# Two-layer attention and expert kernel: output products among the pair weights, a logarithm for a reciprocal, and four moves at the layers' starts

## The chip, the cores and the metric

The kernel runs on one core of one Trainium2 chip. Its engines are TensorE (PE), VectorE (DVE), ScalarE (ACT), GpSimd (POOL) and SyncE (SP, which here only issues transfers); 16 DMA engines move data between HBM and the core's memories, SBUF and PSUM. The metric is the device time of one execution in microseconds, as a median of several.

## The reference

Two layers over 512 tokens of width 1024, all in float32. Both begin with a modulated norm; layer one has differential attention over 8 heads, layer two attention over three dilated groups of keys, whose keys and values come from one shared projection. In layer two each group gives an output and a log-sum, and the groups are mixed by a softmax over these:

```
w = softmax(stack(lses), axis=2)
o = einsum('bsgh,bsghd->bshd', w, stack(outs))
y = o.reshape(b, s, B_OUT_WIDTH) @ w_o
x = x + g_a * y
```

After the attention of each layer comes a norm, a routing to 2 of 32 experts per token, and the experts themselves, whose weights are 6 MB each:

```
h = modulate(rmsnorm(x, norm_ffn), sh_f, sc_f)
x = x + g_f * hier_moe(h, ...)
```

`modulate(h, shift, scale)` is `h * (1 + scale) + shift`, where shift, scale and the gates `g_a` and `g_f` are products of `silu(c)` with the modulation weights `ada_w`.

## The kernel before

Every engine has its own program, written out by hand, in order; semaphores order the engines. Weights arrive in blocks of 2 MB in six ring slots and two more places (XN, T). SP issues them in a fixed order, each when its slot's former block has been used. Tokens stand in chunks of 128 (`c`, four), the model width in tiles of 128 (`k`, eight).

*Start.* Four blocks of modulation weights come first, then the weights of the first projections, `kq 0,0` (two transfers of 1 MB, line 484), then the first values and further modulation blocks. POOL writes a small table of attention biases to DRAM and reads it back skewed, 2 MB in rows of 2 KB (line 569, on the software queue). TensorE reduces the modulation, transposes the normed tokens tile by tile (line 1646, four transposes a tile into one bank), and begins the projection units (line 1671). ScalarE scales each transposed tile into `ht3` (line 743), and counts it on `ht_ready`; a tile's bank is reused four tiles later. After the second unit TensorE needs the bias table (line 1741, eight products against a flip matrix).

*End of an expert phase, start of layer two.* Four last products add the last experts' rows; for each chunk VectorE adds two halves into X (line 1569), and mean and norm of earlier chunks stand between these additions (`mean_square`, `normalised`, lines 1041 to 1049). ScalarE squares each chunk (line 725) and takes the root (line 711). TensorE then transposes all eight tiles (line 1805); ScalarE scales them for keys and values (line 835), VectorE a second time for queries (line 1197, `q_ht`). Then come twelve value units (line 1833), each eight products with a two-instruction float32 form.

*End of layer two's attention.* `stats` turns maxima and sums of the groups; VectorE forms `e0`, `e1` (ScalarE takes their exponential, line 901), `za = e0*sm0 + e1*sm1`, its reciprocal (line 1276), and multiplies both by it (lines 1277, 1278), which is counted on `share`. Between these, evictions of the last two attention steps stand on both engines (`step_probs`, `step_out`). TensorE forms the row of the gate `g_a` (line 1950) once ScalarE has evicted the last step, runs three filler products (line 1953), waits for `share`, and then spreads the weights over the head pairs: for each pair `hp` two products from the 8 rows of `share` (line 1961). VectorE weights the two outputs of the pair by them and adds (lines 1283 to 1285, `o_t`). A pair's banks serve the pair after next too.

*Output projection of layer two.* When all four pairs are done, TensorE runs eight units (line 1975), two halves of each chunk, four products each, one per pair. VectorE multiplies each by the gate row and adds it to X (lines 1295, 1296, `y_added`), with norms of finished chunks between. Ahead of the seventh unit stand the early transposes of chunks 0 and 1 for the routing (line 1634), which wait for `y_added` 6 and the second norm. POOL multiplies the identity by each gate (`gate_diag`, line 581) and, from the first `y_added` on, clears the rows that the experts will add to (lines 604, 577).

*Routing and experts.* VectorE picks experts and slots, POOL gathers the first tokens (line 622), and the blocks' products begin. SP's sixth weight block of the phase waits for this first gather; the earlier ones are loaded during the attention.

Of the kernel before, what the change touches and what calls it, by code (L numbers as in the profile page):

```python
# [15 lines left out]
P = 128  # L16
# [207 lines left out]
def program(nc, t, const, masks, buckets, out):  # L224
    with ExitStack() as ctx:
# [327 lines left out]
        def _(pool):  # L553
# [13 lines left out]
            pool.wait_ge(fb_out, 16)  # L567
            hankel = bass.AP(fb_d.tensor, 0, [[1, P], [FALL, H], [1, S]])
            pool.dma_start(V[:, 0:H * S].rearrange("p (h s) -> p h s", h=H), hankel).then_inc(hank_in, 16)

            for l in range(LAYERS):
# [29 lines left out]
                pool.wait_ge(*s["gate_pe"](1))  # L601
                gate_diag(ga_diag[l], mods[l][:, 40:48])
# [74 lines left out]
        def _(act):  # L677
# [26 lines left out]
            for l in range(LAYERS):  # L704
# [11 lines left out]

                for c in range(TC):
# [16 lines left out]
                if l == 0:  # L734
# [96 lines left out]
                else:  # L831
# [70 lines left out]
                    step_probs(15)  # L902
                    step_out(15)
# [101 lines left out]
        def _(dve):  # L1005
# [28 lines left out]
            for l in range(LAYERS):  # L1034
# [60 lines left out]
                if l == 0:  # L1095
# [4 lines left out]
                    scales(scl, 0, mod[:, 8:16], colV[:, V_NA:V_NA + KC]).then_inc(mod_ready, 1)  # L1100

# [92 lines left out]
                else:  # L1194
# [370 lines left out]
                for c in range(TC):  # L1565
# [19 lines left out]
        def _(pe):  # L1585
# [39 lines left out]
            for l in range(LAYERS):  # L1625
                s, o = sm[l], ov[l]

                def early_turns():
                    pe.wait_ge(*s["y_added"](6))
# [8 lines left out]
                if l == 0:  # L1638
                    pe.wait_ge(*s["xn_ready"](TC))
                    for k in range(KC):  # L1640
                        if k >= 4:
                            pe.wait_ge(*s["ht_ready"](k - 3))
# [6 lines left out]
                    def unit(n):  # L1649
# [16 lines left out]
                        for k, (rows, cols) in enumerate(parts):  # L1666
                            if n == 0:
                                pe.wait_ge(*s["ht_ready"](k + 1))
# [129 lines left out]
                else:  # L1798
                    pe.wait_ge(*s["xn_ready"](TC))
                    for k in range(KC):  # L1800
                        if k >= 4:
                            pe.wait_ge(*s["ht_ready"](k - 3))
                            pe.wait_ge(q_ht, k - 3)
# [430 lines left out]
```

## Time and profile before

| | us |
|---|---|
| median of 3 runs | 1914.36 |
| lowest, highest | 1911.95, 1917.93 |
| profiled execution: time | 1914.19 |
| profiled execution: span, first to last instruction | 1912.4 |

The profile shows one execution. It gives each engine's busy time, groups of instructions by line, the chain of work that ended last (followed back from the last instruction to what released it), and the clock that was granted to TensorE as a share of 2.4 GHz: 0.50 is 1.2 GHz. TensorE was busy 1744.9 us of the span (91%), VectorE 549.9, ScalarE 415.2 and POOL 116.2. PEld is TensorE's loading of the stationary operand, which overlaps its products.

### The profile page before, as it was taken

How to read it: one execution, taken by the hardware profiler on the slowest of the kernel's cores; microseconds unless marked ns; L12 is line 12 of the kernel's file. 1: busy time of each engine (PE TensorE's matmuls, PEld its weight loads, DVE VectorE, ACT ScalarE, POOL GpSimd, SP SyncE). 2: the span in 40 equal slices, each digit the busy share in tenths (PEclk: the TensorE clock that was granted, in tenths of full speed). 3: DMA queues.
4: the chain of work that ended last, by engine and by line, in shares of the span. 5: the costliest groups of instructions: out<-in, count | busy, mean ns of one | idle time of the engine just before them, and what ended most of it. 6: DMA issues, size and time to landing. Idle time of an engine off the chain costs nothing.

```text
span 1912.4 us, 17111 instructions
## 1 busy us (share of the span) xinstructions
PE 1744.9 (91%) x6504; PEld 784.6 (41%) x6504; DVE 549.9 (29%) x1215; ACT 415.2 (22%) x1025; POOL 116.2 (6%) x123
## 2 busy tenths in 40 slices
PE   5999998999989889989798999988999998988897
PEld 2455555443433333333344455543433333333332
DVE  1576554341111011111676122235501111101113
ACT  3233444311111011111400234441311111111110
POOL 1000001010000000000000000001000000000000
PEclk9999998999999999999899999998999999999998
DMA  9981523289999999999766021122499999999995
GB/s 347 337 300 62 203 89 136 120 323 378 410 410 409 409 408 404 391 400 394 260 220 220 0 88 45 45 88 91 193 409 410 409 410 408 407 405 404 395 399 232
DMA packets 186872, 548.26 MB, mean 287 GB/s; under 512 B 12346, under 2 KB 49707, under 8 KB 185759
## 3 DMA queue, kind: packets, MB, share of 16 engines
q1 hardware_dynamic: 153536, 492.85, 66.4%
q0 software_dynamic: 15840, 36.64, 5.2%
q10 hardware_dynamic: 17406, 17.59, 2.9%
q8 instruction: 56, 0.92, 0.2%
q14 instruction: 34, 0.27, 0.0%
HBM read 536.66 MB, written 34.63 MB: 299 GB/s over the span
## 4 chain that ended last, share of the span: by engine, by line
PE 62%; DMA 22%; SPq 9%; DVE 4%; issue 2%; ACT 1%; DVEq 0%
PE psum L2096 17%; DMA ring<-in_moe_w_up_dram 15%; PE psum L1863 9%; PE psum L1671 9%; SPq L447 8%; PE psum L2129 6%; DMA XN<-in_moe_w_up_dram 4%; PE psum L1833 3%; PE psum L1726 3%; PE psum L1975 2%; DMA XN<-in_moe_w_gate_dram 1%; DVE W L1069 1%; DMA ring<-in_a_w_qkv_dram 1%; PE psum L1700 1%; PE psum L1846 1%
## 5 line engine op out<-in xcount | busy, mean ns | idle before, releaser
L2096 PE MATMUL psum<-ring,V 128*64 128x512 f32 (+1 forms) x1648 | 503.9, 628 | 74.5 <-DMA ring<-in_moe_w_up_dram 46.0
L2096 PEld LDWEIGHTS psum<-ring,V 128*64 128x64 f32 (+1 forms) x1648 | 176.2, 154 | 350.1 <-issue 343.6
L2129 PE MATMUL psum<-ring,V 128*64 128x512 f32 (+1 forms) x832 | 226.8, 600 | 5.4 <-issue 2.4
L964 ACT ACTIVATE V<-psum,modall,scls 128x128 f32<-128x128 f32 x312 | 117.2, 456 | 493.2 <-PE psum L2074 493.2
L2096 PE MATMUL psum<-XN,V 128*64 128x512 f32 (+1 forms) x288 | 137.4, 633 | 5.8 <-DMA ring<-in_moe_w_up_dram 3.5
L1069 DVE SCALAR_TENSOR_TENSOR W<-ring,cact,W 128x512 f32<-128x512 f32 (+1 forms) x224 | 138.5, 618 | 7.7
L1474 DVE TENSOR_TENSOR V<-V,psum 128x512 f32<-128x512 f32 x40 | 27.5, 688 | 379.5 <-PE psum L2096 379.5
L1490 DVE SCALAR_TENSOR_TENSOR HT<-psum,slot_gate,W 128x512 f32<-128x512 f32 x80 | 60.1, 751 | 259.2 <-PE psum L2129 259.2
L2129 PEld LDWEIGHTS psum<-ring,V 128*64 128x64 f32 (+1 forms) x832 | 72.5, 144 | 106.8 <-issue 106.8
L1671 PE MATMUL psum<-HT,ring 128*128 128x512 f32 x256 | 115.5, 597 | 0.4 <-DMA ring<-in_a_w_qkv_dram 0.4
L973 ACT ACTIVATE V<-psum 128x512 f32<-128x512 f32 x40 | 23.9, 597 | 378.3 <-PE psum L2096 378.3
L1480 DVE COPY V<-psum 128x512 f32<-128x512 f32 x40 | 27.7, 692 | 259.8 <-PE psum L2107 259.8
L627 POOL DMA_INDIRECT expert_rows<-HT,dst x38 | 38.3, 1008 | 884.4 <-DVE HT L1490 884.4
L1863 PE MATMUL psum<-HT,ring 128*128 128x512 f32 x192 | 89.7, 612 | 0.0
L1863 PE MATMUL psum<-ring 128*128 128x512 f32 x192 | 87.0, 596 | 0.0
L1671 PEld LDWEIGHTS psum<-HT,ring 128*128 128x128 f32 x256 | 47.5, 190 | 55.8 <-issue 54.8
L2096 PEld LDWEIGHTS psum<-XN,V 128*64 128x64 f32 (+1 forms) x288 | 45.4, 163 | 49.5 <-issue 49.5
L2074 PEld LDWEIGHTS psum<-C,V 128*128 128x128 f32 x320 | 36.2, 141 | 55.5 <-issue 55.5
L1671 PE MATMUL psum<-ring,HT 128*128 128x512 f32 x128 | 57.3, 597 | 0.0
L1833 PE MATMUL psum<-ring 128*128 128x512 f32 x128 | 56.9, 597 | 0.0
L1223 DVE SCALAR_TENSOR_TENSOR ring<-psum,colV,W 128x512 f32<-128x512 f32 x24 | 23.8, 990 | 113.4 <-ACT W L856 113.4
L1863 PEld LDWEIGHTS psum<-HT,ring 128*128 128x128 f32 x192 | 36.6, 195 | 44.6 <-issue 44.2
(301 smaller groups left out, 1743.5 us busy)
## 6 DMA issues: line engine op xcount, KB each, us to landing
ring<-in_moe_w_gate_dram SPq DMA_DIRECT2D x52, 2048.0 KB, 23.9
ring<-in_moe_w_down_dram SPq DMA_DIRECT2D x52, 2048.0 KB, 24.9
ring<-in_moe_w_up_dram SPq DMA_DIRECT2D x51, 2048.0 KB, 24.4
ring<-in_ada_w_dram SPq DMA_DIRECT2D x16, 2048.0 KB, 15.6
XN<-in_moe_w_gate_dram SPq DMA_DIRECT2D x9, 2048.0 KB, 24.8
XN<-in_moe_w_up_dram SPq DMA_DIRECT2D x9, 2048.0 KB, 26.0
ring<-in_ada_w_dram ACTq DMA_DIRECT2D x16, 1024.0 KB, 5.2
XN<-in_moe_w_down_dram SPq DMA_DIRECT2D x7, 2048.0 KB, 25.7
```

The costliest lines, as they stand in the source:

```text
L447: sp.dma_start(slot3(n, k), src).then_inc(w_in[SLOT[n]], 16)
L627: pool.indirect_dma_start(ys_d[l], bass.IndirectOffsetOnAxis(ap=rows, axis=0), HT[:, b * D:(b + 1) * D], None, bounds_check=last_row, oob_ ...
L964: ins = act.activation(V[:, 2 * D + b * D + k * P:2 * D + b * D + (k + 1) * P], bank[0][:, q * P:(q + 1) * P], ACT.Identity, bias=mod[:, 2 ...
L1069: ins = dve.scalar_tensor_tensor(acc, w[:, k, :], cact[:, k:k + 1], acc, ALU.mult, ALU.add)
L1490: dve.scalar_tensor_tensor(HT[:, to], bank[6 + hf], slot_gate[:, COLS[p]:COLS[p] + 1], gf_row[:, hf * HALF:(hf + 1) * HALF], ALU.mult, ALU ...
L1671: ins = pe.matmul(bank[n % 2], rows, cols, start=(k == 0), stop=(k == KC - 1))
L1726: ins = pe.matmul(bank[WO_BANKS[0][u]], OT0[k][:, c * P:(c + 1) * P], w3[:, k, :], start=(k == 0), stop=(k == KC - 1))
L1833: ins = pe.matmul(bank[u % 4], rows, slot3(n)[:, k, :], start=(k == 0), stop=(k == KC - 1))
L1863: ins = pe.matmul(bank[n % 2], w[:, k, (hp % 2) * P:(hp % 2 + 1) * P], (HTQ if kind else ht3)[:, k, :], start=(k == 0), stop=(k == KC - 1))
L1975: ins = pe.matmul(bank[WO_BANKS[1][u]], ht3[:, k, c * P:(c + 1) * P], w3[:, k, hf * HALF:(hf + 1) * HALF], start=(k == 0), stop=(k == 3))
L2096: ins = pe.matmul(bank[2 + 2 * i + b][half * w:(half + 1) * w, :], V[:, col:col + w], slot3(x)[:, k, :], start=(k == 0), stop=(k == KC - 1))
L2129: ins = pe.matmul(bank[6 + hf][half * w:(half + 1) * w, :], V[:, col:col + w], slot3(x, 4)[:, k, hf * HALF:(hf + 1) * HALF], start=(k == 0 ...
```

## The change

- *Bias rows later:* POOL waits for the weights of the first projections before it reads the bias table back.
- *Scaling split:* in layer one ScalarE scales the even tiles and VectorE the odd ones (counted on `q_ht`; layer two's counts of it start behind these four).
- *Root table:* at the start of layer two ScalarE takes a root of a constant, so that its table is there.
- *Additions ahead of norms:* at the end of layer one VectorE adds all chunks before it norms the first.
- *First value unit between transposes:* in layer two the eight products of value unit 0 stand between and behind the transposes, two tiles after theirs.
- *Inverse by logarithm:* ScalarE forms `exp(-ln(za))` in the reciprocal's place; `za + zb` moves ahead of VectorE's last eviction.
- *POOL's second gate diagonal* of layer two waits until all four pairs are weighted.
- *Output products while pairs are weighted:* units 0 to 3 accumulate pair by pair, in banks 2, 3, 6 and 7, between the weight rows of the later pairs; units 4 to 7 follow. The early transposes wait for `y_added` 5 in place of 6.

```diff
@@ gpsimd
             pool.wait_ge(fb_out, 16)
+            arrived(pool, AT["kq", 0, 0])
...
                 pool.wait_ge(*s["gate_pe"](1))
+                if l == 1:
+                    pool.wait_ge(o_t, 4)
                 gate_diag(ga_diag[l], mods[l][:, 40:48])
@@ scalar
+                if l == 1:
+                    act.activation(small[:, 44:45], C[:, C_32:C_32 + 1], ACT.Sqrt)
                 for c in range(TC):
...
-                    for k in range(KC):
+                    for k in range(0, KC, 2):
                         act.wait_ge(*s["xt_pe"](k + 1))
                         act.activation(ht3[:, k, :], bank[2 + k % 4], ACT.Identity,
-                                       bias=mod[:, k:k + 1], scale=scl[:, 0, k:k + 1]).then_inc(s["ht_ready"].sem, 1)
+                                       bias=mod[:, k:k + 1], scale=scl[:, 0, k:k + 1]).then_inc(s["ht_ready"].sem, 2)
...
                     step_probs(15)
+                    act.wait_ge(w_arg, 2)
+                    act.activation(HT[0:H, 3072:3584], HT[0:H, 3072:3584], ACT.Ln).then_inc(w_exp, 1)
+                    act.wait_ge(w_exp, 2)
+                    act.activation(HT[0:H, 3072:3584], HT[0:H, 3072:3584], ACT.Exp, scale=-1.0).then_inc(w_exp, 1)
                     step_out(15)
@@ vector
+                    dve.wait_ge(mod_ready, 1)
+                    for k in range(1, KC, 2):
+                        dve.wait_ge(*s["xt_pe"](k + 1))
+                        dve.tensor_scalar(ht3[:, k, :], bank[2 + k % 4], scl[:, 0, k:k + 1], mod[:, k:k + 1], ALU.mult, ALU.add).then_inc(q_ht, 1)
...
+                    dve.tensor_tensor(za, za, zb, ALU.add).then_inc(w_arg, 1)
                     step_probs(15)
-                    step(dve.tensor_tensor(za, za, zb, ALU.add))
-                    step(dve.reciprocal(za, za))
+                    dve.wait_ge(w_exp, 3)
...
-                    if l == 0:
-                        n1 = sm[1]
-                        if c >= 1:
-                            mean_square(n1["ss_ready"], n1["rms_arg"], c - 1)
+                    if l == 0 and c >= 2:
+                        mean_square(sm[1]["ss_ready"], sm[1]["rms_arg"], c - 2)
+                if l == 0:
+                    n1 = sm[1]
+                    for c in range(TC):
                         if c >= 2:
-                            normalised(n1["rms_root"], n1["xn_ready"], c - 2)
-                if l == 0:
-                    mean_square(n1["ss_ready"], n1["rms_arg"], TC - 1)
-                    for c in range(TC - 2, TC):
+                            mean_square(n1["ss_ready"], n1["rms_arg"], c)
                         normalised(n1["rms_root"], n1["xn_ready"], c)
@@ tensor
-                    pe.wait_ge(*s["y_added"](6))
+                    pe.wait_ge(*s["y_added"](6 if l == 0 else 5))
...
+                    def first_value(k):
+                        if k == 0:
+                            arrived(pe, AT["v", 1, 0])
+                        pe.wait_ge(*s["ht_ready"](k + 1))
+                        ins = pe.matmul(bank[0], ht3[:, k, 0:P], slot3(AT["v", 1, 0])[:, k, :], start=(k == 0), stop=(k == KC - 1))
+                        if k == KC - 1:
+                            ins.then_inc(s["proj_pe"].sem, 1)
...
                         ins.then_inc(s["xt_pe"].sem, 1)
+                        if k >= 2:
+                            first_value(k - 2)
+                    for k in (KC - 2, KC - 1):
+                        first_value(k)
...
-                    for u in range(GROUPS * TC):
+                    for u in range(1, GROUPS * TC):
...
-                    for hp in range(4):
-                        if hp >= 2:
-                            pe.wait_ge(o_t, hp - 1)
+                    def weight_rows(hp):
                         for i in range(2):
                             ins = pe.matmul(bank[(4, 0)[hp % 2] + i], W[0:H, 2560 + hp * P:2560 + (hp + 1) * P],
                                             HT[0:H, 2048 + S * i:2048 + S * (i + 1)], start=True, stop=True)
                         ins.then_inc(share_pe, 1)
...
+                    weight_rows(0)
+                    weight_rows(1)
+                    pe.wait_ge(o_t, 1)
+                    weight_rows(2)
                     arrived(pe, AT["wo", 1, 0])
+                    pe.wait_ge(*s["gate_row"](2))
+                    for k in range(4):
+                        pe.wait_ge(o_t, k + 1)
+                        for u in range(4):
+                            out_part(u, range(k, k + 1))
+                        if k == 0:
+                            pe.wait_ge(o_t, 2)
+                            weight_rows(3)
+                    for u in range(4, 2 * TC):
                         if u == 6:
                             early_turns()
-                        if u >= 4:
-                            pe.wait_ge(*s["y_added"]((1, 2, 5, 6)[u - 4]))
...
+                        if u >= 6:
+                            pe.wait_ge(*s["y_added"](u - 1))
+                        out_part(u, range(4))
...
-WO_BANKS = ((0, 1, 6, 2, 3, 4, 0, 1), (0, 1, 2, 3, 0, 1, 0, 1))
+WO_BANKS = ((0, 1, 6, 2, 3, 4, 0, 1), (2, 3, 6, 7, 0, 1, 0, 1))
```

`out_part(u, ks)` runs the products of unit `u` for the pairs `ks` into its bank and counts the unit when the last pair is done.

## Rows read from the trace of the kernel before

**Rows 1.** Two stages: PE, PEld, DVE, ACT, POOL busy; clock; DMA share; GB/s.

```profile
46.90:280.00 233.10, 233.05 (x813) 120.55 (x814) 147.08 (x331) 83.95 (x237) 0.00 (x0) 1.00 0.57 205
...
1382.50:1876.00 493.50, 450.56 (x1708) 179.86 (x1708) 56.12 (x80) 71.71 (x177) 37.38 (x37) 0.97 1.02 404
```

**Rows 2.** Waits of SP's own queue, 1350 to 1400 us: us, times, longest.

```profile
SPq L447 <- DMA V<-xn_scratch,tok: 12.6, 1, 12.6
```

**Rows 3.** Timeline from 30 us: start, duration, instruction, idle time ahead and releaser.

```profile
41.17 5.36 PE L1646 MATMUL psum<-C,XN 128*128 128x128 f32 x32
...
41.90 5.94 ACT L743 ACTIVATE HT<-psum,modall,scls 128x512 f32<-128x512 f32 x8 [2.27 <-PE psum L1646]
...
46.95 8.85 PE L1671 MATMUL psum<-HT,ring 128*128 128x512 f32 x20 [0.43 <-DMA ring<-in_a_w_qkv_dram]
```

**Rows 4.** DMA queues from 35.67 to 41 us: packets, MB, share.

```profile
q0 software_dynamic: 310, 1.27, 63.8%
q1 hardware_dynamic: 723, 0.73, 42.9%
```

**Rows 5.** Stretch from 42 to 45 us, columns as in Rows 1.

```profile
42.00:45.00 3.00, 3.00 (x16) 3.00 (x15) 0.00 (x0) 2.90 (x4) 0.00 (x0) 0.50 1.05 368
```

**Rows 6.** Line 569, the bias table's transfer: time to landing.

```profile
DMA to landing us min/median/max: 14.1/14.1/14.1
```

**Rows 7.** Timeline of the layer boundary, columns as in Rows 3.

```profile
930.81 2.60 DVE L1569 TENSOR_TENSOR X<-X,psum 128x512 f32<-128x512 f32 x4 [1.53 <-PE psum L2200]
...
934.61 1.28 ACT L711 ACT_TABLE_LOAD   x1
...
935.91 0.20 ACT L711 ACTIVATE small<-small 128x1 f32<-128x1 f32 x1
...
940.65 0.75 DVE L1049 TENSOR_SCALAR XN<-X,small 128x1024 f32<-128x1024 f32 x1
...
941.46 6.11 PE L1805 MATMUL psum<-C,XN 128*128 128x128 f32 x32 [10.73 <-DVE XN L1049]
...
943.43 6.38 DVE L1197 TENSOR_SCALAR ring<-psum,scls,modall 128x512 f32<-128x512 f32 x8 [2.02 <-ACT HT L835]
```

**Rows 8.** Busy time and granted clock from 941 to 946 us.

```profile
941.00:946.00 5.00, 4.54 (x22) 4.54 (x22) 2.85 (x5) 4.15 (x5) 0.00 (x0) 0.50 1.07 352
```

**Rows 9.** Timeline from 1290 us, VectorE and POOL, columns as in Rows 3.

```profile
1293.13 0.69 DVE L1230 COPY W<-psum 128x512 f32<-128x512 f32 x1 [0.45 <-DVE HT L1273]
...
1294.45 3.34 DVE L1276 RECIPROCAL HT<-HT 8x512 f32<-8x512 f32 x1
...
1298.36 1.90 POOL L581 TENSOR_TENSOR T<-C,modall 128x1024 f32<-128x1024 f32 x1 [5.78 <-PE psum L1950]
1298.43 2.37 DVE L1278 TENSOR_TENSOR HT<-HT 8x512 f32<-8x512 f32 x1
```

**Rows 10.** Chain that ended last: start, duration, engine, tile, line.

```profile
1298.27 2.58 PE psum L1953 x6
...
1300.86 1.99 PE psum L1961 x4
...
1304.94 7.21 PE psum L1961 x8
...
1314.24 22.96 PE psum L1975 x48
...
1338.70 1.97 PE psum L1634 x16
```

**Rows 11.** Busy time and granted clock of three stretches from 1302 us.

```profile
1302.00:1304.00 2.00, 2.00 (x6) 0.75 (x5) 1.12 (x2) 0.00 (x0) 0.00 (x0) 1.00 0.00 0
1304.00:1306.00 2.00, 1.61 (x4) 0.54 (x3) 1.97 (x4) 0.00 (x0) 0.00 (x0) 0.70 0.00 0
...
1318.00:1320.00 2.00, 2.00 (x6) 0.86 (x5) 0.00 (x0) 0.00 (x0) 0.00 (x0) 0.89 0.00 0
```

**Rows 12.** Groups by line from 1300.5 to 1348 us: busy, mean ns.

```profile
L1295 DVE TENSOR_TENSOR W<-psum,T 128x512 f32<-128x512 f32 x8 | 5.5, 692 | 19.2 <-PE psum L1975 19.2
```

More of the change, by code:

```diff
@@ L1638, in _, with turned_in @@
                 if l == 0:
+                    def turned_in(k):
+                        if k % 2:
+                            pe.wait_ge(q_ht, k // 2 + 1)
+                        else:
+                            pe.wait_ge(*s["ht_ready"](k + 1))
                     pe.wait_ge(*s["xn_ready"](TC))
@@ L1641, in _ @@
                         if k >= 4:
-                            pe.wait_ge(*s["ht_ready"](k - 3))
+                            turned_in(k - 4)
                         elif k < 2:
@@ L1667, in unit @@
                             if n == 0:
-                                pe.wait_ge(*s["ht_ready"](k + 1))
+                                turned_in(k)
                             if k == 2 and n - 1 in TILE_OF:
@@ L1802, in _ @@
                             pe.wait_ge(*s["ht_ready"](k - 3))
-                            pe.wait_ge(q_ht, k - 3)
+                            pe.wait_ge(q_ht, k - 3 + KC // 2)
                         for c in range(TC):
@@ L1806, in _ @@
                         ins.then_inc(s["xt_pe"].sem, 1)
+                        if k >= 2:
+                            first_value(k - 2)
+                    for k in (KC - 2, KC - 1):
+                        first_value(k)
                     def half_reduce(u):
                         if u == 0:
-                            pe.wait_ge(q_ht, KC)
+                            pe.wait_ge(q_ht, KC + KC // 2)
                         if u >= 1:
@@ L1853, in tile @@
                         if n == 1:
-                            pe.wait_ge(q_ht, KC)
+                            pe.wait_ge(q_ht, KC + KC // 2)
                         if n >= 2:
@@ L1956, in _ @@
                         pe.wait_ge(*turned[hd](N_STEPS))
-                    for hp in range(4):
-                        if hp >= 2:
-                            pe.wait_ge(o_t, hp - 1)
+                    w3 = slot3(AT["wo", 1, 0], 4)
+                    def weight_rows(hp):
                         for i in range(2):
@@ L1963, in _, with out_part @@
                         ins.then_inc(share_pe, 1)
-                    pe.wait_ge(o_t, 4)
-                    arrived(pe, AT["wo", 1, 0])
-                    w3 = slot3(AT["wo", 1, 0], 4)
-                    for u in range(2 * TC):
-                        hf, c = out_unit(1, u)
+                    def out_part(u, ks):
+                        hf, c = out_unit(1, u)
+                        for k in ks:
+                            ins = pe.matmul(bank[WO_BANKS[1][u]], ht3[:, k, c * P:(c + 1) * P], w3[:, k, hf * HALF:(hf + 1) * HALF],
+                                            start=(k == 0), stop=(k == 3))
+                        if ks[-1] == 3:
+                            ins.then_inc(s["wo_pe"].sem, 1)
+                    weight_rows(0)
+                    weight_rows(1)
+                    pe.wait_ge(o_t, 1)
+                    weight_rows(2)
+                    arrived(pe, AT["wo", 1, 0])
+                    pe.wait_ge(*s["gate_row"](2))
[7 more added lines that the diff above has]
+                    for u in range(4, 2 * TC):
                         if u == 6:
                             early_turns()
-                        if u >= 4:
-                            pe.wait_ge(*s["y_added"]((1, 2, 5, 6)[u - 4]))
-                        for k in range(4):
-                            ins = pe.matmul(bank[WO_BANKS[1][u]], ht3[:, k, c * P:(c + 1) * P], w3[:, k, hf * HALF:(hf + 1) * HALF],
-                                            start=(k == 0), stop=(k == 3))
-                        ins.then_inc(s["wo_pe"].sem, 1)
+                        if u >= 6:
+                            pe.wait_ge(*s["y_added"](u - 1))
+                        out_part(u, range(4))
                 def stay_warm(n):
```

3 lines of the change are left out of this document (1 added, 2 removed).

## The prediction

> **What bounds the kernel now.** I read the span by stages first: the busy times of each engine in long stretches [rows 1]. From 46.9 to 280 us TensorE is busy 233.05 of 233.10 us, and the other attention and projection stages look alike: there time is TensorE's, and a stage that begins earlier ends earlier. In the expert phases the DMA share is 1.02 (1382.5 to 1876 us): there the weights' stream sets the pace. That stream cannot run ahead, because the sync engine issues the sixth weight block only after the first gather has landed, and the gather waits for the routing [rows 2]. So a microsecond saved ahead of a gather moves the whole stream and the end by a microsecond; one saved inside the stream is worth nothing. All edits lie ahead of one of the two gathers. The rest is read stretch by stretch: the chain of work that ended last, then the timeline, and for TensorE the granted clock.
>
> The profiled execution took 1914.19 us (span 1912.4 and 1.8 around it), 0.17 under the median of 1914.36. The sum is made against 1914.2; a median may lie 0.2 higher.
>
> **Start: bias rows later, scaling split.** The first projection began at 46.95 after TensorE had waited 0.43 us for its weights [rows 3]. While these were on their way the software queue, which then carried the bias table's 2 MB, moved 1.27 MB from 35.67 to 41 us, and the weights' queue 0.73 of the 2.1 MB that the first projection needs [rows 4]. Without the table these need 5.4 us at the 0.375 MB a us that both queues moved, and land at about 41.1. But the transposes ahead of the projection start at 41.17 and end at 46.53 [rows 3], and what stands ahead of them doesn't wait for the transfer that is moved. So 0.4 us is gained, not 5.6.
>
> Does the split move the transposes' end? ScalarE scales one tile in 0.74 us (5.94 for 8) [rows 3]. But the clock granted from 42 to 45 us is 0.50, so 1.2 GHz [rows 5], and there TensorE is slower than that. As an estimate, a transpose of 128 columns takes a quarter of the 0.43 us that 512 columns need below: 0.11 us at 2.4 GHz, 0.22 at 1.2, a tile of four 0.88. Three us at half the clock are 14 transposes, the other 18 take 2.0 us, together 5.0 of the 5.36 measured. So ScalarE is hardly the bound, and VectorE's help saves next to nothing; at the full clock throughout the transposes would need 3.6, and 1.7 more be gained. I take -0.4; bounds -2.1 and 0.
>
> The price: the table (14.1 us from issue to landing while it shared the engines [rows 6]) leaves at 41.2 and lands near 55.3, and the table products follow the first two projections, 14.7 us of 16 instructions of 0.43 us each and one small product, so near 61. It has some 6 us of cover, given by these two; each us that it lands later than that costs one. The new wait stands on POOL, where behind it only work of the layer's end is queued. The other weights share the engines with the table later instead of earlier, and by 58 us the same bytes have moved.
>
> **Layer boundary: additions ahead of norms, root table early.** VectorE's two additions per chunk take 1.30 us (2.60 for four), and the first root waited for a table load of 1.28 us at 934.61 [rows 7]. In the new order VectorE adds four chunks from 930.8 to 936.2 with one small operation between, ScalarE squares and roots without a load, then the four norms follow from 936.4, 0.95 each (0.75 [rows 7] and a reciprocal), with 0.4 for a root before the third and again before the fourth: 941.0 instead of 941.4. -0.5; at most the load's 1.28, at worst 0.3 for the roots that now queue behind.
>
> The Trainium skill (ScalarE: Activation LUTs, What ACT_TABLE_LOAD costs) puts a drain of 1.38 us behind each load of 1.28. By that the preload would be worth 1.38 more and the sum would come to 1908.0; the rows have the root 0.02 us behind the load's end (935.91), so the drain doesn't count here.
>
> **First value unit between transposes.** The eight products of the first unit, two instructions of 0.43 us each, now run between transposes. In the trace the transposes (6.11 us) look paced by VectorE (6.38 for 8) [rows 7], which promises up to 2.4 us: 6.1 less the 3.6 that they need at 2.4 GHz. But TensorE had been idle for 10.7 us, and the clock stood at 0.50 to 946 [rows 7, 8]: 20 transposes at 0.22 and 12 at 0.11 make 5.8 us, so TensorE was about as late as VectorE. Interleaved, products that ran at 2.4 GHz behind the transposes run at 1.2 among them. Until the clock rises either order does the same work, then either needs the rest. I take 0; bounds -2.4 (the clock rises at once) and +1.2 (it rises 2.5 us later).
>
> **Tail of the pair weighting: inverse and POOL.** The reciprocal of 3.34 us goes, and the second gate diagonal no longer runs against the last product (2.37 us [rows 9], where an addition of 512 columns takes 0.69 [rows 12]). But the chain doesn't pass there: it goes through three filler products from 1298.27 to 1300.85, and the weight rows follow at 1300.86 [rows 10]. `share` came at 1300.80 [rows 9], and TensorE would not have taken it earlier. The logarithm and exponential replace it on ScalarE (an estimate of 0.7 us each, from 0.74 for 512 columns [rows 3]), ahead of `step_out(15)`, which waits later for TensorE anyway. The addition `za+zb` (0.7) now stands before VectorE's last eviction and delays it, and so the last values, the gate and the fillers: by 0.3, since VectorE waited 0.45 there [rows 9]. So +0.3; bounds 0 and +0.7. The POOL work moved behind `o_t` 4 has the output products as cover (2 us of VectorE idle there); what follows it on POOL, the clearing of rows, waits for the first addition anyway.
>
> **Output products between weight rows.** P is the start of the weight rows (1300.86). One instruction takes 0.43 us at 2.4 GHz (2.58 for six) [rows 10], a weight-row pair or an output unit's quarter of four or two of them. Before: two pairs to P+3.7, `o_t` 1 at P+4.1, then two pairs in 7.21 us, `o_t` 4 and the eight units from P+13.4 to P+46.7, with a wait for y_added 6 before the early transposes (P+37.8) [rows 10]. The clock is part of that: full at 1302 to 1304, it fell at 1304.8 (mean 0.70) while TensorE was busy with 8-row products, and rose at 1318.4 (mean 0.89), 4.2 us after the first 128-row product [rows 10, 11].
>
> After, with the fall at the same place: the third pair at 1.2 GHz from P+4.1 to P+7.6; the first quarter of four units, five instructions in the 4.2 us until the clock rises at P+11.8, three more to P+13.1; the fourth pair to P+14.9; two quarters to P+21.7 (`o_t` 3 and 4 long there); then units 0 to 3 end at P+22.6 to P+25.2 and units 4 and 5 at P+28.6 and P+32.0. Next late is VectorE: five units at 1.45 (two additions of 0.69 [rows 12] and the gaps), two norms at 1.2 (0.75 [rows 7], their mean, root and reciprocal) and about 1.1 of the table load that no longer hides, 10.8 us from unit 0's end: the second chunk is normed at P+33.6. Early transposes 1.97, two units 6.88: P+42.5 against P+46.7. So -4.2. Without any fall the same sum gives P+38.9, -7.8; with the clock rising only behind the fourth pair, +0.9. The waits for the output weights and for the gate row, which the new order puts ahead of the first quarter, fell long before.
>
> Sum: -0.4 - 0.5 + 0 + 0.3 - 4.2 = -4.8, 1909.4 us.
>
> **Rivals.** (1) The clock holds. 128-row products now stand among the 8-row ones, and no slow stretch follows: 1914.2 - 0.6 - 7.8 = 1905.8. For it: these products begin at P+5.8, before only at P+13.4. Against: the clock fell at P+3.9, earlier than either. Chance 0.25. The Trainium skill (TensorE: Matmul & The Clock Gate, Why this matters for your kernels) asks for a TensorE without idle gaps to keep its full clock; by that this rival wins, since the new order has hardly a gap. The row speaks against it: busy 2.00 of 2.00 us from 1302 to 1304 [rows 11], it lost the clock all the same.
> (2) The clock rises late: the fourth pair, 8 rows again, stands among the output products and puts the rise behind it. Then the output stage gains nothing: 1914.2 - 0.6 + 0.9 = 1914.5. Chance 0.12.
> (3) Slower: the mixed stretch never earns the full clock, and all four interleaved quarters and the fourth pair run at 1.2 GHz. Each us at 1.2 GHz past P+11.8 costs half a us, so the 4.8 gained are spent when it lasts to P+21.4; through unit 3 it costs 13.3: 1922.7. Against: output products alone raised the clock in 4.2 us. Chance 0.07.
> (4) The start gains its bound (clock at full in the transposes): 1.7 more, 1907.7; chance 0.1, and the forecast keeps 0.46.
>
> **How the numbers follow.** About 0.3%, 5.7 us, can be told from no change. The forecast (0.46) has a range of its own from 1907 to 1912, and some 0.14 of it lies below 1908.6; with rival 1 (0.24 of its 0.25) and most of rival 4 (0.07) faster gets 0.45. The rest of the forecast, rival 2 and what is left of rivals 1 and 4 make 0.48 for the same. Rival 3 is the 0.07 for slower. The range from 1904.5 to 1914.0 takes in the forecast, rival 4 and most of rival 1; it leaves out rival 3, half of rival 2 (0.06) and the low end of rival 1 (0.05), 0.18 together.
>
> **What would show it.** The first projection starts near 46.5 with no DMA wait, the table products without one near 61. The first transposes of layer two start 0.5 us earlier against the layer's last row product, without a table load ahead, and the second value unit begins where it did. `share` comes some 4 us ahead of the weight rows, behind the fillers still. In the output stage the clock's row shows a fall near P+4 and a rise near P+12; no fall means rival 1, a rise after P+18 rival 2. The interval from the first weight row to the last output unit falls from 46.7 to 42.5. I'm wrong if the fillers don't stand between `share` and the weight rows, or if the expert stream doesn't move with the gather.

## The result and the profile after

| | before | after |
|---|---|---|
| median of 5 runs each, us | 1915.69 (1911.95 to 1917.93) | 1902.81 (1902.14 to 1905.55) |
| ratio, 95% interval | | 0.9938 (0.9923 to 0.9952) |
| profiled execution: time, span | 1914.19, 1912.4 | 1902.81, 1901.0 |

A second set of 8 runs of the changed kernel (e4, below) had a median of 1905.93 and a ratio of 0.9945 (0.9928 to 0.9963). So the change made the kernel faster by 0.55 to 0.62%, where 0.25% was predicted. The first set's median lies below the predicted range of 1904.5 to 1914.0, the second's inside it. Both spans can be cut at the same instructions, from the timelines; the last column is the forecast's for that stretch, and P is the start of the first weight row of the pair weighting (1300.86 before, 1296.73 after):

| stretch, us | before | after | difference | forecast |
|---|---|---|---|---|
| to the first projection | 46.95 | 43.08 | -3.9 | -0.4 |
| to the first addition at layer one's end | 883.86 | 883.44 | -0.4 | 0 |
| to layer two's first transpose | 10.65 | 9.84 | -0.8 | -0.5 |
| to the first key product | 105.66 | 106.51 | +0.9 | 0 |
| to the first weight row (P) | 253.74 | 253.86 | +0.1 | +0.3 |
| to the last output product | 46.67 | 42.53 | -4.1 | -4.2 |
| to the first expert product | 37.22 | 37.97 | +0.7 | 0 |
| to the landing of the last weights | 491.31 | 490.50 | -0.8 | 0 |
| to the end | 36.34 | 33.27 | -3.1 | 0 |

Two stretches make the miss: the start and the tail, the last row. The timeline of after at the start, TensorE's fourth modulation block, transposes and first projection, and POOL's read of the table; columns as in [rows 3], with which the lines are to be compared:

```profile
35.41 1.92 PE L1629 MATMUL psum<-ring,W 128*32 128x512 f32 x16
...
39.55 3.69 PE L1663 MATMUL psum<-C,XN 128*128 128x128 f32 x32
43.08 8.75 PE L1688 MATMUL psum<-HT,ring 128*128 128x512 f32 x20
...
41.52 0.92 POOL L570 DMA_DIRECT2D V<-bias_scratch  x1 [14.00 <-DMA ring<-in_a_w_qkv_dram]
```

The last line is the new wait at work: the table leaves once the weights have landed, at 41.5 (41.1 was worked out). The projection waits for nothing, and the transposes take 3.69 us where they took 5.36. The stretch from 35 to 48 us, columns as in [rows 1], shows why: the clock is full (1.00).

```profile
35.00:48.00 13.00, 12.65 (x81) 8.51 (x81) 3.88 (x8) 5.16 (x7) 0.92 (x1) 1.00 1.07 374
```

In before the fourth block's products and a window over them show what came ahead of [rows 5]: 1.68 us without work, then the clock at 1.2 GHz.

```profile
35.67 3.28 PE L1618 MATMUL psum<-ring,W 128*32 128x512 f32 x16 [1.68 <-DMA ring<-in_ada_w_dram]
```

```profile
36.00:38.00 2.00, 2.00 (x12) 0.40 (x8) 0.00 (x0) 0.00 (x0) 0.00 (x0) 0.50 1.10 372
```

The layer boundary of after, for [rows 7]: six additions in a row, no table load ahead of the root, and the transposes 9.84 us behind the first addition instead of 10.65.

```profile
926.52 3.93 DVE L1582 TENSOR_TENSOR X<-X,psum 128x512 f32<-128x512 f32 x6 [1.53 <-PE psum L2241]
...
930.67 0.20 ACT L714 ACTIVATE small<-small 128x1 f32<-128x1 f32 x1 [0.36 <-DVE small L1050]
...
936.36 2.82 PE L1830 MATMUL psum<-C,XN 128*128 128x128 f32 x12 [9.52 <-DVE XN L1058]
```

The tail of the pair weighting: the last factor of `share` ends at 1291.93, and the weight rows start 4.8 us later, behind the gate and the six filler instructions, as foreseen. VectorE's and TensorE's timelines of after:

```profile
1291.26 0.67 DVE L1291 TENSOR_TENSOR HT<-HT 8x512 f32<-8x512 f32 x1
...
1292.27 1.96 PE L1977 MATMUL psum<-T,C 128*128 128x512 f32 x4 [1.26 <-ACT XN L886]
1294.06 2.74 PE L1980 MATMUL psum<-C 128*128 128x512 f32 x6
1296.73 1.55 PE L1988 MATMUL psum<-HT,W 8*128 8x512 f32 x3
```

The output stage: the chain of after, for [rows 10], and the windows at the low clock and behind it, for [rows 11].

```profile
1296.80 1.92 PE psum L1988 x4
...
1300.82 3.78 PE psum L1988 x4
1304.59 5.04 PE psum L1995 x8
1309.64 1.91 PE psum L1988 x4
1311.55 7.94 PE psum L1995 x18
...
1319.58 0.70 DVE W L1308
...
1330.46 1.94 PE psum L1645 x16
1332.40 6.88 PE psum L1995 x16
```

```profile
1301.00:1307.00 6.00, 6.00 (x7) 2.15 (x8) 3.62 (x6) 0.00 (x0) 0.00 (x0) 0.50 0.01 3
1308.00:1312.00 4.00, 4.00 (x9) 1.34 (x8) 0.41 (x1) 0.00 (x0) 0.00 (x0) 1.00 0.00 0
```

The clock was low from about P+4 to P+10.6, and from 1301 to 1307 us TensorE was busy for 6.00 of 6.00 us at the low clock. Unit 0 was done at P+22.8, the early transposes began at P+33.7, and the stage ended at P+42.5. One reading of the prediction is set right by the timelines: the clock fell not among busy products but in or next to the wait of 0.39 us for the first weighted pair (the first line is before, where it fell at 1304.8, the second after):

```profile
1304.94 7.19 PE L1961 MATMUL psum<-HT,W 8*128 8x512 f32 x8 [0.39 <-DVE HT L1285]
```

```profile
1300.82 3.78 PE L1988 MATMUL psum<-HT,W 8*128 8x512 f32 x4 [0.39 <-DVE HT L1298]
```

### The profile page after: what moved, and what is told of

Read it like the earlier page. It is cut to its first block, busy times and chain, and to the rows that moved or that the text cites. A ratio compares the mean times of both kernels' runs of the same rounds, so it can differ in the third digit from the quotient of the medians.

```text
span 1901.0 us, 17119 instructions
## 1 busy us (share of the span) xinstructions
PE 1736.3 (91%) x6504; PEld 780.1 (41%) x6504; DVE 547.8 (29%) x1218; ACT 414.4 (22%) x1024; POOL 115.6 (6%) x123
## 4 chain that ended last, share of the span: by engine, by line
PE 65%; DMA 21%; SPq 6%; DVE 5%; issue 2%; ACT 1%; ACTq 0%; DVEq 0%
PE psum L2137 19%; DMA ring<-in_moe_w_up_dram 14%; PE psum L1890 9%; PE psum L1688 9%; PE psum L2170 7%; SPq L447 6%; DMA XN<-in_moe_w_up_dram 4%; PE psum L1743 3%; PE psum L1860 3%; DVE W L1078 1%; DMA XN<-in_moe_w_gate_dram 1%; PE psum L2115 1%; PE psum L1717 1%; PE psum L1617 1%; PE psum L1995 1%
## 5 line engine op out<-in xcount | busy, mean ns | idle before, releaser
L2137 PE MATMUL psum<-XN,V 128*64 128x512 f32 (+1 forms) x288 | 130.7, 607 | 5.4 <-DMA ring<-in_moe_w_up_dram 3.2
L2115 PEld LDWEIGHTS psum<-C,V 128*128 128x128 f32 x320 | 36.3, 141 | 54.7 <-issue 54.7
```

The source lines that it names most:

```text
L2115: ins = pe.transpose(to[:, q * P:(q + 1) * P], V[:, b * D + k * P:b * D + (k + 1) * P], ident)
L2137: ins = pe.matmul(bank[2 + 2 * i + b][half * w:(half + 1) * w, :], V[:, col:col + w], slot3(x)[:, k, :], start=(k == 0), stop=(k == KC - 1))
```

## The experiments

All are held against runs of the kernel before on the same chip (medians 1913.3 to 1914.8). Behind "Measured" stand the ratio to these with its 95% interval and the median in us. Executions of one kernel spread by 1.5 to 16 us, so intervals are some +-3 us, and the traces carry most of the weight.

**Start.** e1: before, with both edits of the start alone.

> The kernel before with the two edits of the start alone (bias rows later, scaling split). Theory A (transfer): before, the table's transfer left at 32.16 us and ran beside the fourth modulation block; TensorE stood idle 1.68 us for that block, lost its clock, and needed 3.28 us for its 16 products (after: 1.92) and 5.36 for the transposes (after: 3.69). By A no wait for that block is left, the transposes take 3.7, the first projection starts at 43.2 and the time falls by 3.7 us against the kernel before. Theory B (split): only the transposes' 1.7 us are from an edit, the rest is chance: the start lies between 43 and 45.5. Theory C (chance): the start is near 46.5 in some executions of either kernel; the time falls by 0.4. On the tail (from the landing of the last weights to the end, 36.5 before, 33.4 after): if an edit of layer two shortens it, it is 36.5 here; if it is chance, it can be anything from 33 to 37.

Measured: 0.9973 (0.9955 to 0.9990), 1909.04. The first projection starts at 44.66, without a wait for its weights, inside theory B's span; but the transposes take 5.36 us at a low clock, with the split as without it, so theory A's 3.7 didn't come. The tail is 36.51.

e2: after, with the table early.

```diff
-            arrived(pool, AT["kq", 0, 0])
```

> The changed kernel with the bias table read as early as before; the scaling split stays. Theory A (transfer): TensorE waits again 1 to 2 us for the fourth modulation block, which lands near 35.7, its 16 products take 2.5 to 3.3 us, and the first projection starts at 45.5 to 47, with a wait for its weights; 2.5 to 3.7 us slower than the changed kernel. Theory B (split): the transposes stay at 3.7 us and the start at 43 to 44, no later. Theory C (chance): no wait over 0.5 us for the block, the start anywhere between 43 and 46.

Measured: 0.9975 (0.9956 to 0.9993), 1910.92. The first projection starts at 47.24, behind 1.07 us of waiting for its weights; TensorE waited 1.52 us for the fourth block, lost its clock and took 3.39 us for it. These are theory A's numbers to within 0.2 us, but e3 and e5 take its reason away.

e3: after, with ScalarE scaling all eight tiles.

```diff
-                    for k in range(0, KC, 2):
+                    for k in range(KC):
```

> The changed kernel with ScalarE scaling all eight tiles again; the table stays late. Theory A (transfer): no wait for the fourth block, clock at full through the transposes, which ScalarE now paces with 0.74 us a tile: the first projection starts near 44 and its first unit ends 0.5 to 1.2 us later than in the changed kernel; that is all that the split is worth. Theory B (split): the transposes take 5.4 us again and the start lies at 45 or later, 1.7 us or more lost.

Measured: 0.9934 (0.9912 to 0.9956), 1902.48. The start is at 43.10, and the transposes take 4.23 us instead of 3.69: the split is worth 0.5 us. TensorE waited 1.36 us for the fourth block, though the table was late, and kept its clock. So the table isn't what holds that block back.

e4: after once more.

> The changed kernel once more, for a second trace. If the start's gain is an edit's, the first projection starts again within 0.5 us of 43.2 and TensorE's clock is full from 30 us on. If the tail's 33.4 us from the last weights to the end are an edit's, they come again within 0.5; if they are chance, they differ by 1 us or more, and the times with them.

Measured: 0.9945 (0.9928 to 0.9963), 1905.93. The start is at 42.84 and the tail takes 33.53: both come again.

e5: after, with the table behind the fourth block.

```diff
-            arrived(pool, AT["kq", 0, 0])
+            arrived(pool, AT["mod", 0, 3])
```

> The changed kernel, but the bias table is read back as soon as the fourth modulation block has landed (near 35.2 us), not after the first projection's weights. Theory A1 (landing): what sets the start with an early table is the landing of the first projection's weights, whatever the clock does: the 2.1 MB of these and the table's 2 MB share the engines from 35.2 on, 4.1 MB at 0.375 MB a us make 10.9 us, so the first projection starts at 45 to 46.5 with a wait of 1 to 4 us for its weights. Theory A2 (clock): the start is set by TensorE, which without a table beside the fourth block keeps its clock: 42.8 to 44.7 as in the changed kernel, without a wait for weights.

Measured: 0.9950 (0.9934 to 0.9967), 1905.65. The start is at 42.79, without a wait. That is A2's number, and A1's arithmetic failed. The queues from 36 to 39.5 us (packets, MB, share) tell why: the table, issued at 35.38, moved nothing there, and everything that moved was the weights'.

```profile
q1 hardware_dynamic: 1196, 1.22, 110.2%
```

In before the table was issued at 32.16, moved nothing until 36, and then took the larger part (40 to 42 us). Both queues moved the same number of packets, but a packet of the table holds some 4 KB and one of the weights 1 KB:

```profile
q0 software_dynamic: 147, 0.60, 80.2%
q1 hardware_dynamic: 149, 0.15, 23.6%
```

So its first bytes move 4 to 5 us behind its issue, and the fourth block (35.67) has landed by then. What it delays is the first projection's weights, not the block.

e10: before, with two fillers ahead of the fourth block.

```diff
+                if i == 3:
+                    for _ in range(2):
+                        pe.matmul(bank[3], ones, C[:, 0:512], start=True, stop=True)
```

> The kernel before, with two filler products (1.7 us) where TensorE waits 1.7 us for the fourth modulation block; the output does not depend on them. The table stays early. Theory (both bounds lie near 47): the clock now holds from 34 to 40 us and the transposes end at 43 to 45, but the first projection still starts at 46.5 to 47.5, now behind a wait of 2 to 4 us for its weights, which the table keeps back; no gain. Rival (TensorE's clock alone sets the start): it starts at 43 to 45.

Measured: 0.9997 (0.9981 to 1.0013), 1915.11. The clock holds for the fourth block, the transposes end at 44.53, and the projection starts at 46.56 all the same, as by the theory:

```profile
46.56 2.07 PE L1674 MATMUL psum<-HT,ring 128*128 128x512 f32 x2 [2.03 <-DMA ring<-in_a_w_qkv_dram]
```

e13 and e16: before, unchanged.

> The kernel before once more, for a second trace. Theory (landing): the early table keeps the first projection's weights back, so the first projection starts at 46.5 to 47.3 us again, whether or not TensorE loses its clock ahead of it. The tail: if its 36.3 us belong to the kernel before they come again within 0.5; if the clock there is chance, 33 to 37.

> The kernel before, a third trace. As for the second: by the theory (landing) the first projection starts at 46.5 to 47.3 us; a start below 46 would speak against it. The tail is between 33 and 37 us if the clock there is chance, 36.3 if it belongs to the kernel.

Measured (1912.97 and 1915.02, one run each): the same kernel, with other clocks, has the same start (the first line is e13, the second e16):

```profile
46.80 1.70 PE L1671 MATMUL psum<-HT,ring 128*128 128x512 f32 x2 [2.30 <-DMA ring<-in_a_w_qkv_dram]
```

```profile
47.25 1.22 PE L1671 MATMUL psum<-HT,ring 128*128 128x512 f32 x1 [3.22 <-DMA ring<-in_a_w_qkv_dram]
```

Neither waited for the fourth block. The 0.43 us of waiting in [rows 3] was one execution's, in which TensorE came late by chance; elsewhere it waits 1.1 to 3.2 us for the weights.

e14: before, with the table's wait alone.

> The kernel before with one edit of the change alone: the bias table waits for the first projection's weights. Theory (landing): this wait alone gives the start's gain; the first projection starts at 42.2 to 46 us, by how TensorE's clock stands in the transposes, without a wait for its weights, and the time falls by 2 to 4 us against before. Rival (the split is needed too): 46 or later.

Measured: 0.9980 (0.9966 to 0.9994), 1910.98. The start is at 43.01, without a wait, so this edit alone gives the start's gain.

Over all traces:

| table | first projection starts at | by what |
|---|---|---|
| early (before, e2, e9, e10, e13, e16) | 46.95, 47.24, 46.81, 46.56, 46.80, 47.25 | landing of its weights, six of six |
| late (after, e1, e3 to e8, e11, e12, e14, e15) | 43.08, 44.66, 43.10, 42.84, 42.79, 43.87, 42.59, 42.92, 42.20, 45.94, 43.01, 43.50 | end of the transposes, twelve of twelve |

The late starts differ by TensorE's clock: 44.66 and 43.87 have a fall in the transposes (5.36 us), 45.94 has one in the fourth block too, and the others have none. The medians are 46.9 and 43.05, a difference of -3.8.

**Output stage.** e6: after, with the old order.

```diff
-                    weight_rows(0)
-                    weight_rows(1)
...
+                    for hp in range(4):
+                        if hp >= 2:
+                            pe.wait_ge(o_t, hp - 1)
+                        weight_rows(hp)
+                    pe.wait_ge(o_t, 4)
```

> The changed kernel with layer two's output products in the order of before (all pairs' weight rows, then eight units, the old banks, early transposes behind y_added 6). Theory (order of the output products): from the first weight row to the last output unit 46.7 us again in place of 42.5, with the clock's rise at P+17.5 in place of P+10.6; the time rises by 4.2 against the changed kernel. Rival (the clock did it by chance): 42.5 to 46.7, whichever; no constant loss. The start is as in the changed kernel, 42.8 to 44.7.

Measured: 0.9963 (0.9943 to 0.9983), 1907.89; from P to the end of the last unit it is 46.76 us. Over all traces the old order took 46.67 to 46.76 (eight), the new one 42.53 to 42.68 (five) and 44.14 once (e12), where the clock stayed low to P+13.9:

```profile
1298.20:1307.00 8.80, 8.74 (x10) 3.34 (x11) 3.87 (x7) 0.00 (x0) 0.00 (x0) 0.50 0.01 2
```

e7: after, without the fillers.

```diff
-                    for _ in range(3):
-                        pe.matmul(bank[5], ones, C[:, 0:512], start=True, stop=True)
```

> The changed kernel without the three filler products (six instructions) between the gate row and the weight rows; the output does not depend on them. Theory (fillers bound): the share is there 5 us before the weight rows, so they start 2.6 us earlier, and the output stage keeps its 42.5: 2.6 us faster than the changed kernel. Rival (the fillers keep the clock): with them gone the clock falls earlier, by as much as P moves, and rises no earlier relative to the first output products: the stage grows to 43.5 to 45, and 0 to 1.5 us are left.

Measured: 0.9945 (0.9928 to 0.9962), 1904.17, no gain that can be told. The weight rows follow the gate's start after 3.36 us instead of 4.46. The gate's products, which stand ahead of the place of the fillers, happened to run at the low clock (3.42 us instead of 1.96), as in e4 and e5, where the rows follow after 6.15. So without the fillers the rows come 2.8 us sooner than in these two, as the theory says; but the stage takes 44.30: the clock falls at the same distance from P and stays low for 10 us. This is inside the rival's range; e12 had such a long fall with the fillers, so one trace doesn't show that their absence caused it.

```profile
1300.50:1310.00 9.50, 9.50 (x11) 3.68 (x12) 3.81 (x6) 0.00 (x0) 0.00 (x0) 0.50 0.01 2
```

e8: after, with the first quarter ahead of the third pair.

```diff
-                    pe.wait_ge(o_t, 1)
-                    weight_rows(2)
...
-                        if k == 0:
-                            pe.wait_ge(o_t, 2)
-                            weight_rows(3)
+                        if k < 2:
+                            weight_rows(k + 2)
```

> The changed kernel with the first quarter of the output units 0 to 3 ahead of the third pair's weight rows, not behind it, and the second quarter ahead of nothing but the fourth pair's. Theory (8-row products lose the clock, 128-row products keep it): 128-row products now follow 3.7 us after the first weight row, the clock keeps to 1.00 or falls for at most 3 us, and unit 0 is done at P+20 to P+21 in place of P+22.8: the stage takes 39.5 to 41. Rival (the fall comes whatever stands there): the clock falls at P+4 for 6 to 7 us as in the changed kernel, and unit 0 is done at P+22 to P+24.

Measured: 0.9948 (0.9932 to 0.9964), 1903.82; the stage takes 41.11 us, and unit 0 is done at P+21.3. The clock falls near P+4 again but rises near P+7:

```profile
1301.00:1305.00 4.00, 3.58 (x5) 1.71 (x6) 2.16 (x4) 0.00 (x0) 0.00 (x0) 0.57 0.02 4
1305.30:1309.30 4.00, 4.00 (x10) 1.40 (x9) 0.74 (x2) 0.00 (x0) 0.00 (x0) 1.00 0.00 0
```

Each theory is half right: the fall comes all the same, but lasts 3 to 4 us instead of 6 to 7 (so too in e11 and e15).

**Layer boundary and value unit.** e12: after, with the old order of additions and norms, without the early root, and with the first value unit behind the transposes.

> The changed kernel with the additions and norms at the end of layer one in their old order, without the early root, and with the first value unit behind all transposes. Theory (these edits give nothing that is seen): from the first projection's start to the first transposes of layer two 892.5 to 894.5 us, the range that the kernels with either order have shown, and 105.7 to 106.2 from there to layer two's first key product, against 105.9 to 107.5 with the new order. Rival (0.5 us gained as predicted): the transposes start 0.5 us later against the last row product's end than in the changed kernel, above 10.0 us behind it.

Measured: 1902.43 (one run). It is 10.66 us from the first addition to the first transpose, against 9.82 to 9.84 in every kernel with the new order (ten) and 10.65 to 10.67 in every one with the old: -0.8, whatever the clock, so the theory that nothing is seen fails. How much of it is the order and how much the early root was not separated. The distance from the last row product, by which the rival was put, spreads from 7.5 to 11.4 and tells nothing. The first value unit leaves its bank 12.9 us behind the first transpose, 12.9 to 13.2 in the other kernels with the old order, 13.0 to 13.6 in eight with the new and 12.1 and 12.3 in two (e6, e15): +0.4 mostly. The clock decides: it rose 3.1 and 3.5 us behind the first transpose in e6 and e15, and 5.0 to 6.0 in the eight; with the old order it rose at 3.3 to 5.3. At like clocks the new order is no slower: 12.1 and 12.3 stand against 12.9 in e12 and e14, where it rose at 3.3 and 3.4. Whether it makes the clock rise later, the runs don't show.

**Tail.** e9: before, with three fillers where TensorE waits for the last weights of a layer.

```diff
+                        if i and p == NB - 1:
+                            for _ in range(3):
+                                pe.matmul(bank[0], ones, C[:, 0:512], start=True, stop=True)
```

> The kernel before, with three filler products (2.6 us at the full clock) in each layer's last expert phase, where TensorE waits 3 to 4 us for the last weights; the output does not depend on them. Theory (the clock): in every trace so far TensorE waits 3.1 to 4.0 us there, and the tail behind it takes 36.3 to 36.5 us where the clock then stood low for 6 us and once more for 4, and 33.0 to 33.6 where it stood low for 4 us or not at all; the edits don't reach there. With the wait filled the clock holds, the tail takes 32.5 to 33.5 us without any edit of the change, and layer one's last 32 gate and up products take 6.9 to 7.2 us in place of 8.78; 2 to 5 us faster than before. Rival (an edit of the change shortens the tail): the tail stays at 36.3 us here.

Measured: 0.9988 (0.9969 to 1.0006), 1914.18; the trace has 32.98 us of tail and 7.09 for the 32 products in either layer, as the clock's theory says, but the times gained nothing that can be told. e13's trace of the kernel before fits that: its tail took 33.04 (e16: 33.28) without a filler; and layer one's 32 products took 7.0 to 7.1 without one in e2, e3, e8, e12 and e16 too. The six us from the landing of the last weights, in before and in e13:

```profile
1876.06:1882.06 6.00, 6.00 (x16) 2.02 (x18) 0.00 (x0) 0.00 (x0) 0.00 (x0) 0.53 0.90 356
```

```profile
1878.16:1884.16 6.00, 6.00 (x28) 2.43 (x30) 0.00 (x0) 0.00 (x0) 0.00 (x0) 1.00 0.93 360
```

It is the same kernel with the same wait ahead (3.27 and 3.34 us), but 16 and 28 products are done. So 36.3 does not belong to the kernel.

**A faster version.** e11: e8's order and e9's fillers on the changed kernel. e15: the same with e10's fillers as well.

> The changed kernel with the first quarter of the output units ahead of the third pair's weight rows, and with three filler products where TensorE waits for the last weights of either layer. Theory (the clock): the output stage takes 41.1 us again in place of 42.5, the tail 32.5 to 33.5, layer one's last gate and up products 6.9 to 7.2 in place of 8.78: some 3 us faster than the changed kernel, and 13 to 17 faster than before. Rival (what is gained goes into the next wait): as the changed kernel, within 1 us.

> The kernel with the first quarter ahead and the filled waits for the last weights, with two filler products more where TensorE waits for the fourth modulation block. Theory (the clock): where that wait is filled, the products of the fourth block take 1.92 us; the products are sent whether TensorE would have waited or not, so in executions without a wait they cost up to 1.7 us: the first projection starts at 42.5 to 44.7 and never later. Against the same kernel without these two the time is within 1 us, with a narrower spread. Rival: 1 to 2 us slower, since the wait is mostly short.

Measured: e11 0.9927 (0.9909 to 0.9946), 1900.87 (six runs, 1898.55 to 1902.84), with an output stage of 41.08, a tail of 31.9 and 7.09 for layer one's products. It is the lowest median of all, though its interval overlaps that of the changed kernel. e15 had 0.9955 (0.9937 to 0.9973), 1904.41 (six runs, 1903.80 to 1905.27): the spread is narrower, as the theory said, but the median is 3.5 us above e11's, more than either side expected, though the intervals overlap. The two fillers take 1.9 us, and the late traces without them waited 0 to 1.4 us for that block.

## Why the prediction was wrong

**Start: wrong, and the step that failed.** -0.4 was predicted, -3.9 came in the profiled pair. The landing without the table (41.1; 41.5 measured) was nearly right, though 2.1 MB at 0.375 MB a us take 5.6 us and not 5.4, and so was the table's own (55.3; 55.5). What failed is "So 0.4 us is gained, not 5.6", which took the transposes' place (41.17 to 46.53) for fixed. It was one draw: behind 1.68 us of idleness the clock had fallen, and the fourth block had cost 3.28 us instead of 1.92, a term the sum did not have; the transposes then cost 5.36 instead of 3.69. The bound that held in all six traces with the early table was the landing near 47; the other path, TensorE's, ends between 42.2 and 46.5 over all traces. The block's 1.36 us belonged into the bound, -3.5 then instead of -2.1, and the forecast nearer to it than to -0.4: the traces give -3.8 between medians. Rival 4, held at 0.1, was nearest to what happened, and itself too short. The first explanation (theory A) fell too: the table can't hold back the fourth block, since it moves nothing until that block has landed.

**The split:** "next to nothing" was right, 0.5 us where the clock is full (e3).

**The table's cover:** there was no wait, as said, but 2.2 us of room (landing 55.5, first table product at 57.67), not 6, since the products came earlier with the start.

**Layer boundary: right, term mis-sized.** -0.5 was predicted, -0.8 measured without spread. **Value unit:** 0 was predicted, +0.4 came mostly, inside the bounds and by their cause: the clock rose later.

**Pair weighting's tail: right.** +0.3 was predicted. From the last eight transposes to the weight rows it is 9.01 us against 8.91: +0.1. The fillers stand between, and the reciprocal was worth nothing: from the gate's start to the weight rows it is 4.54 us with it (before) and 4.46 without (after).

**Output products: right in mechanism and size.** With the forecast in brackets: the fall came at P+4, the rise at P+10.6 (P+11.8), unit 0 at P+22.8 (P+22.6 to P+25.2 for the four), the early transposes at P+33.7 (P+33.6), the end at P+42.5 (P+42.5). That the total fits to 0.1 us is partly luck: the rise came 1.2 us early, and the prediction's own 10.8 us behind P+22.6 make P+33.4, not P+33.6. Rival 1 (no fall) came in none of ten traces; a later rise, in the direction of rival 2, came once in six with this order and cost 1.6 us. The routing stretch behind the stage, put at 0, took 37.2 to 37.95 us in the eight traces with the old order and 37.95 to 38.6 in the ten with the new, 37.96 in the middle of the six with this one: some 0.5 us of the gain goes there, and the runs don't show why.

**The tail: not foreseen, and not an edit by itself.** It took 3.1 us off the profiled pair. What repeats, -3.8, -0.8, +0.4, +0.1, -4.1 and +0.5 (routing), makes -7.7, 1906.5 from 1914.2; the second set's median is 1905.93, the first set's 1902.81. The tail was 36.1 to 36.5 in four of seven traces that lacked the late table or all of layer two's edits, and 33.0 to 33.6 in all eight that had the late table and most of layer two's edits (kernels with a filled wait left aside). Whether that is chance or a place of the fall that shifts with the earlier start, the runs don't settle.

## What to carry to other kernels

When two paths end within half a us of each other in one profile, find out which of them moves from execution to execution: a wait of 0.43 us on a DMA can be the end of a path that always binds, with a TensorE that happened to be late. A stretch at half the clock behind a short idle time belongs in the bounds with all the products in it, not only those next to the edit. A gain that comes from the order of TensorE's products can be foreseen by walking through instructions at either clock, with the place of the fall taken from the trace; here the steps were off by up to 1.2 us and the total by 0.1.

## What was not expected of the hardware

- The table's transfer on the software queue moved nothing for some 4 us behind its issue (32.16 to 36; 35.38 to 39.5). Then it had four times the weights' rate (from 40 to 42 us in before 0.60 MB against 0.15) with as many packets as they had (147 and 149), each four times as large. So an issue 3.2 us later let most of the weights through first.
- TensorE kept its clock over idle times of 1.36 and 1.20 us and lost it over 1.52, 1.68 and 1.19: the length alone doesn't decide. In the output stage it fell in a wait of only 0.39 us (before, after) or within 0.5 us behind it (e4, near 1303.7), and stood low while TensorE was busy 6.00 of 6.00 us.
- Identical instructions behind an identical wait took 9.8 us (before) or 7.1 us (e13) for the same 32 products: two profiles of one kernel can differ by 3 us in a stretch that no edit touches.
